# Relative bias of a hybrid decoder trunk: one product into four partitions instead of four into 128

## The edit

One product with the table itself as stationary operand (4 columns) gives the strips of all four heads in partitions 0 to 3. One evacuation of 4 x 640 follows. The write of head h reads partition h 128 times through a step of zero. The broadcast table `tabB` and its copy on GpSimd are gone, as are the waits on banks and strips that the products of heads 1 to 3 had.

```diff
-        tabB = am.rearrange("p (h n) -> p h n", h=4)
-        strips = mix[:, 0:H0 * NB].rearrange("p (h n) -> p h n", h=H0)
+        strips = mix[0:H0, 0:NB]
 ...
             def strip_write(h):
-                sp.wait_ge(strip_ready, h + 1)
-                sp.dma_start(scratch[h:h + 1].rearrange("h (p m) -> p h m", m=SKEW)[:, :, 0:NB], strips[:, h:h + 1, :]
-                             ).then_inc(strip_out, 16)
+                sp.wait_ge(strip_ready, 1)
+                sp.dma_start(scratch[h:h + 1].rearrange("h (p m) -> h p m", m=SKEW)[:, :, 0:NB],
+                             strips[h:h + 1, :].unsqueeze(1).to_broadcast([1, 128, NB])).then_inc(strip_out, 16)
 ...
-            nc.gpsimd.tensor_copy(tabB[0:33, :, :], tab[0:33, :].unsqueeze(2).to_broadcast([33, H0, 128])
-                                  ).then_inc(tabB_ready, 1)
 ...
-            def strip(h):
-                act.wait_ge(strip_ps, h + 1)
-                b = STRIP_BANK[h]
-                nc.scalar.activation(strips[:, h, :].rearrange("p (c n) -> p c n", c=2), P[:, b:b + 2, 0:NB // 2],
-                                     ACT.Copy).then_inc(strip_ready, 1)
-
-            strip(0)
+            act.wait_ge(strip_ps, 1)
+            nc.scalar.activation(strips.rearrange("p (c n) -> p c n", c=2), P[0:H0, 6:8, 0:NB // 2], ACT.Copy
+                                 ).then_inc(strip_ready, 1)
             act.wait_ge(consts, 1)
             norm_factor(0)
-            strip(1)
             split_in(2)
-            strip(2)
-            strip(3)
 ...
-            def strip(h):
-                if h == 0:
-                    pe.wait_ge(tabB_ready, 1)
-                    pe.wait_ge(t_in, 32)
-                if h == 1:
-                    pe.wait_ge(ln_done, 1)
-                if h == 2:
-                    pe.wait_ge(pm_free, 1)
-                if h == 3:
-                    pe.wait_ge(strip_ready, 2)
+            def strip():
+                pe.wait_ge(t_in, 32)
                 for c in range(2):
-                    mm = nc.tensor.matmul(P[:, STRIP_BANK[h] + c, 0:NB // 2], tabB[0:33, h, :],
-                                          oh[0:33, c * NB // 2:(c + 1) * NB // 2], start=True, stop=True)
+                    mm = nc.tensor.matmul(P[0:H0, 6 + c, 0:NB // 2], tab[0:33, :], oh[0:33, c * NB // 2:(c + 1) * NB // 2],
+                                          start=True, stop=True)
                 mm.then_inc(strip_ps, 1)
 ...
-            strip(0)
+            strip()
 ...
             third_tile(range(0, 4))
-            strip(1)
             third_tile(range(4, 8)).then_inc(mm_done, 1)
-            strip(2)
             pe.wait_ge(pm_free, 2)
             product(1, 1, 128, zh, zl, KD, 256, range(0, 4))
-            strip(3)
             lambdas()
             product(1, 1, 128, zh, zl, KD, 256, range(4, 8)).then_inc(mm_done, 1)
-            pe.wait_ge(strip_ready, 3)
             unit("in0", 1, 0, zh, zl, between=lambda: scores(0))
```

More of the change, by code:

```diff
@@ L34 @@
 WEIGHTS_FIRST = (3, 9, 11, 14)
-STRIP_BANK = (6, 4, 0, 4)
 POOL_AT = (11, 13, 14, 15)
@@ L269, in hybrid_trunk @@
         mm_half, yf_half = sem("mm_half"), sem("yf_half")
-        tabB_ready, strip_ps, strip_ready, strip_out = (sem("tabB_ready"), sem("strip_ps"), sem("strip_ready"),
+        strip_ps, strip_ready, strip_out = (sem("strip_ps"), sem("strip_ready"),
                                                         sem("strip_out"))
@@ L1851, in scores @@
                 if s == 0:
-                    pe.wait_ge(strip_ready, H0)
                     pe.wait_ge(pm_free, 4)
```

## The program it belongs to

```python
dist = p_blk[:, None] - k_pos[None, :]
causal = (dist >= 0)[None, None]
bias = jnp.transpose(table[rel_bucket(jnp.maximum(dist, 0))], (2, 0, 1))[None]   # table: 32 buckets x 4 heads
def probs(qh, kh):
    s = jnp.einsum('bqhd,bkhd->bhqk', qh, kh) * scale + bias
    return jax.nn.softmax(jnp.where(causal, s, -jnp.inf), axis=-1)
```

## Baseline

| | us |
|---|---|
| median of 3 runs (lowest to highest) | 1307.25 (1307.08 to 1310.15) |
| the profiled execution's own time | 1307.62 |
| span of the profile | 1305.9 |
| TensorE busy | 1285.4 (98% of the span) |
| VectorE busy | 641.1 (49%) |
| ScalarE busy | 502.1 (38%) |
| GpSimd busy | 374.3 (29%) |
| DMA, mean rate over the span | 108 GB/s (140.88 MB) |

### Profiler output for the unedited kernel

One profiled execution on the slowest core, in us unless ns is written; L12 is line 12 of the kernel. 1 busy time (PEld: TensorE's weight loads), 2 busy tenths in 40 slices (PEclk: granted clock), 3 DMA queues, 4 the chain that ended last, 5 costly groups with the idle time before them and its releaser, 6 DMA issues.

```text
span 1305.9 us, 27642 instructions
## 1 busy us (share of the span) xinstructions
PE 1285.4 (98%) x11347; PEld 1076.4 (82%) x11347; DVE 641.1 (49%) x1038; ACT 502.1 (38%) x809; POOL 374.3 (29%) x584
## 2 busy tenths in 40 slices
PE   8999999999999999999999999999999999999997
PEld 6767588888888888888888888887888888888886
DVE  6456644333333333358877888876633333332232
ACT  6233544222222323226565565654532222222321
POOL 1004313212122201047554645553312121211100
PEclk9999999999999999999999999999999999999999
DMA  7658522242223322220212222132322223233211
GB/s 259 224 167 286 172 91 102 82 177 94 99 96 108 126 97 89 67 94 34 63 68 98 69 95 80 51 98 84 111 97 96 96 96 100 92 124 130 90 45 66
DMA packets 32139, 140.88 MB, mean 108 GB/s; under 512 B 4633, under 2 KB 6937, under 8 KB 20154
## 3 DMA queue, kind: packets, MB, share of 16 engines
q1 hardware_dynamic: 32058, 139.75, 31.6%
HBM read 128.63 MB, written 11.11 MB: 107 GB/s over the span
## 4 chain that ended last, share of the span: by engine, by line
PE 90%; DVE 5%; ACT 2%; issue 1%; DMA 1%; POOL 0%; SPq 0%; DVEq 0%; POOLq 0%
PE P L1780 64%; PE P L2138 10%; PE P L2327 2%; PE P L2388 1%; PE P L2313 1%; DVE wl L1524 1%; PE P L2147 1%; PE P L1858 1%; PE P L2357 1%; PE P L2153 1%; PE P L2321 1%; DMA hT<-xT 1%; PE P L2368 1%; PE P L1990 1%; PE P L2339 1%
## 5 line engine op out<-in xcount | busy, mean ns | idle before, releaser
L1780 PE MATMUL P<-zh,wh 128*128 128x260 f16 x1712 | 329.2, 273 | 2.2 <-DVE wl L1227 2.1
L1780 PE MATMUL P<-zl,wh 128*128 128x260 f16 x1712 | 329.0, 273 | 0.0
L1780 PE MATMUL P<-zh,wl 128*128 128x260 f16 x1712 | 329.0, 273 | 0.0
L1207 DVE SCALAR_TENSOR_TENSOR wl<-stage,wh 128x2048 f16<-128x2048 f32 (+1 forms) x75 | 185.4, 2472 | 195.4 <-ACT wh L793 192.8
L1780 PE MATMUL P<-arena,wh 128*128 128x260 f16 x1816 | 276.1, 273 | 0.9 <-DVE hT L1424 0.3
L1780 PEld LDWEIGHTS P<-arena,wh 128*128 128x128 f16 x1816 | 175.6, 97 | 28.7 <-issue 1.2
L1780 PEld LDWEIGHTS P<-zh,wh 128*128 128x128 f16 x1712 | 164.2, 97 | 34.3 <-issue 6.4
L1780 PEld LDWEIGHTS P<-zh,wl 128*128 128x128 f16 x1712 | 165.6, 97 | 25.9
L1780 PEld LDWEIGHTS P<-zl,wh 128*128 128x128 f16 x1712 | 165.4, 97 | 25.8
L1780 PE MATMUL P<-arena,wl 128*128 128x260 f16 x908 | 174.5, 273 | 0.0
L793 ACT ACTIVATE wh<-stage 128x2048 f16<-128x2048 f32 (+1 forms) x80 | 161.8, 2023 | 3.6 <-PE P L1780 3.6
(11 more groups left out here) (378 smaller groups left out, 1645.3 us busy)
## 6 DMA issues: line engine op xcount, KB each, us to landing
stage<-w_gu SPq DMA_DIRECT2D x44, 1024.0 KB, 4.9
stage<-w_in SPq DMA_DIRECT2D x23, 1024.0 KB, 5.0
stage<-w_dn SPq DMA_DIRECT2D x16, 1408.0 KB, 6.0
arena<-cache_k SPq DMA_DIRECT2D x32, 256.0 KB, 3.6
stage<-w_out SPq DMA_DIRECT2D x8, 1024.0 KB, 5.5
arena<-cache_v SPq DMA_DIRECT2D x32, 256.0 KB, 3.2
arena<-delta_state SPq DMA_DIRECT2D x8, 512.0 KB, 3.9
o_ds<-arena SPq DMA_DIRECT2D x8, 512.0 KB, 6.7
```

Source lines behind the costliest of these rows:

```text
L1207: nc.vector.scalar_tensor_tensor(out=wl[:, j, 0:words], in0=stage[:, j, 0:words], scalar=WS, in1=wh[:, j, 0:words], op0=MUL, op1=SUB).then ...
L1780: mm = nc.tensor.matmul(pm[j][:, c, :], w[:, wslot, o:o + 128], x[:, k, c * CH:(c + 1) * CH], start=(k == first and w is wh and x is xh), ...
```

## On the chip

New time over old: 1.015, so slower.

| | before | after |
|---|---|---|
| median, us (4 runs each) | 1307.7 | 1327.89 |
| lowest to highest, us | 1307.08 to 1310.15 | 1326.92 to 1329.21 |
| the profiled execution's own time, us | 1307.62 | 1329.21 |
| span of its profile, us | 1305.9 | 1327.5 |

The ratio is 1.015, 95% interval 1.0138 to 1.0162: the change costs 20.2 us.

A forecast was written before the change was run, and what follows sets the result against it. The prediction took TensorE to bound this stretch; a sixth weight unit 28 us late, less 3.8 us won, made plus 24 us on 1307.25, about 1331 us. It predicted 1330 us, range 1303 to 1346 us.

The forecast's parts named there:

- The gain of the three products: TensorE's chain between halves of projection tiles: taking three of four bias products off it wins about 3.8 us.
- The price of a one-partition write: Scratch writes: 320 KB from one partition at a sixteenth of 389 GB/s takes 13.5 us (estimate) instead of 4.7.
- The sixth 1 MB weight unit as the term that sets the time: Its load behind SyncE's writes starts near 92 us, lands at 97; ScalarE converted it at 69.31, so 28 us late.
- the 54 of the sum: SyncE's order ahead of the sixth unit's load: four writes of 13.5 us are 54 us, counted from near 22 us.
- the transfers between them: Between the four writes: some 4 MB of weights, cache pages and bias reads add about 4 x 4 us.
- The fifth unit: Weight load behind the writes, wanted at 54.40 us: comes late as well, but within the same delay as the sixth.
- The 3.8 us of gain subtracted from the delay: Net time: 28 us late at the sixth unit, less the 3.8 us won on TensorE, gives plus 24 us.

## Review

### Why the prediction was right, and where its steps were not

The main cause of the measured 20.2 us (1307.7 to 1327.89) is the read of one SBUF partition 128 times. A write of 320 KB to the scratch landed in 13.9 us instead of 4.7, and held up the weight loads behind it in SyncE's order. With that transfer alone put into the kernel before, it took 1329.54 us, and with the single product alone 1304.25 us.

- **The gain of the three products, put at 3.8 us.** Measured by itself it is 3.7 us (1307.99 to 1304.25). This step held.
- **The price of a one-partition write, put at 13.5 us** as an estimate: a sixteenth of the best rate shown, 389 GB/s, for 320 KB. It landed in 13.9 us. That it came so near is in part luck: where only the write moves, the rate is 27 to 29 GB/s and not 24.3, so the bytes take an estimated 11.7 us (327,680 B at 28 GB/s), and some 2 us of start and landing were not in the sum. Spread over 16 partitions the write landed in 5.5 us and the kernel took 1308.1 us, so the number of partitions is what counts. The Trainium skill, "SBUF — State Buffer", section "Door 1: The DMA port swizzle (why `[64,N]` ≈ `[32,N]`)", says that DMA bandwidth depends on how many of 16 ports the partitions reach, and gives 32 bytes a cycle at 850 MHz for each. Worked out from those figures, one port gives an estimated 27.2 GB/s; the trace agrees with 27 to 29. That the limit is the port's and not the partition's, no run here shows.
- **The sixth 1 MB weight unit as the term that sets the time.** This step held: the chain of waits runs from the four writes through this unit's load to ScalarE, VectorE and a score product at 98.04 us, 20.3 us later than before. Its size was put too high: 28 us late at ScalarE against 24.2 measured (93.54 and 69.31 us). The load went out at 86.78 us and not at 92. The four writes took 55.6 us (4 x 13.9) against the 54 of the sum, but the transfers between them added only 9.2 us to them and not 16; the load then took 6.7 us and not 5.
- **The fifth unit, said to come late "within the same delay".** This held for the end, though not for where TensorE stands: ScalarE waited 20.64 us for the fifth unit, to 71.90 us, and TensorE stood 18.57 us behind ScalarE. When the sixth unit's turn came, 0.89 us of waiting was left for TensorE, and that last wait set the start from which nothing came back.
- **The 3.8 us of gain subtracted from the delay.** This step failed. A loss set by SyncE's order does not get smaller because TensorE arrives at the wait sooner. With the old products and the new write the score product behind the sixth unit starts at 98.61 us, with both changed at 98.04: of the 3.8 us 0.6 are left. The times of the two kernels, 1329.54 and 1327.89 us, are too near to each other for their intervals to show this by themselves. What does make ScalarE's 24.2 us into the 20.3 us of the score product is slack of 3.9 us that the kernel before had on this way. That the two numbers are so close is luck.
- **Not seen:** GpSimd clears a buffer only after all four writes, which stopped TensorE for 1.99 us, ahead of the last wait. Likewise the granted clock, 1.00 before, fell to 0.64 over the 20 us in which TensorE stood almost all the time; right after the stop a group of score products took 2.08 us against 1.13, nearly what the lower of the two levels, 1.2 GHz, gives against 2.4.

So the 1330 us came near 1327.89 with the right way through the kernel and terms that erred both ways. What the order on SyncE is worth was tested: with weight loads moved ahead of the still slow writes the kernel took 1316.4 us, and was 3.0 us ahead of the kernel before until 99 us. The fourth write cost in both places where it was tried (1316.4 and 1315.19 us). TensorE waited there for cache loads that SyncE had issued late: in the first place SyncE stood until the write had landed, 14.25 us in the chain of waits, and the loads behind came 6.4 us later than before; in the second it took 7.94 us for one step right behind the write. So what costs is again what SyncE does behind a slow write. Whether the write's time on the DMA engines costs anything apart from that, no run here shows.

### What to carry to other kernels

A broadcast that a transfer makes out of one partition is paid at one partition's rate, here about 28 GB/s: 320 KB landed in 13.9 us against 4.7 from 128 partitions. With sixteen source partitions it landed in 5.5 us, and the kernel lost nothing. Before work is taken off a compute engine and given to a transfer, look at what is queued behind it in the same order, and at which in-order engine waits for that: here 3.7 us of products were sold for late weights, at a net loss of 20.2 us. And a gain that lies in front of a wait which something else sets is not worth its face value: of the 3.8 us only 0.6 showed behind the wait.

### What the runs showed of the hardware that was not expected

A slow transfer also holds up the engine that issues. With the second one-partition write in flight, SyncE took 14.10 us for a group of four cache loads, against 4.17 us before. Each load there is two steps: SyncE reads a page number from SBUF (L374) and issues the transfer (L375). The chain of waits of the kernel after, cut to 40 to 56 us, shows both steps slow:

```profile
41.96 7.96 SPq L375
49.97 2.56 SPq L374
```

Behind the first write the first read of a page number alone took 8.11 us, against a median of 0.27. In the run with the loads ahead of the writes, SyncE took 11.59 us behind the fourth write to issue one store (L437), against 0.43 in the kernel before. With sixteen source partitions the second group of four loads took 5.61 us. So the time that SyncE needs for a load is not fixed: it grew here while a slow transfer was in flight. The store reads no page number, so a slow read of SBUF by SyncE is not the whole reason. Which part its queue has in it, and which part its read of partition 0 beside the partition that the write reads, was not separated.
